# Expert products with the terms of the high part of the rows first, and a later wait for the low part

## The diff under test

`up` is split into a high function (two terms that need only `xh`) and a low one (the term with `xl`). In a further block TensorE waits for the rounding of the rows, issues the six high terms of the first three of eight column groups, then waits for `xl`, issues the three low terms and goes on. `up` itself issues the low term after the two high ones in group 0 and ahead of them in the other groups; the first blocks' waits are unchanged. `down` waits for `hth`, issues the four high terms of the first half, then waits for `htl` and issues the two low terms; its second half has high terms and then low terms. The number of products is unchanged. One wait is added for each `down`, and one for each further block's `up`.

```diff
-            def up(q, s, ks, last=None):
+            def up_high(q, s, k):
+                x, w = slice(k * P, (k + 1) * P), slice(k * 2 * FF, (k + 1) * 2 * FF)
+                nc.tensor.matmul(G_P[q], xh[q][:, x], gh[s][:, w], start=(k == 0), stop=False)
+                return nc.tensor.matmul(G_P[q], xh[q][:, x], gl[s][:, w], start=False, stop=(k == KC - 1))
+
+            def up_low(q, s, k):
+                x, w = slice(k * P, (k + 1) * P), slice(k * 2 * FF, (k + 1) * 2 * FF)
+                nc.tensor.matmul(G_P[q], xl[q][:, x], gh[s][:, w], start=False, stop=False)
+
+            def up(q, s, ks):
                 for k in ks:
-                    x, w = slice(k * P, (k + 1) * P), slice(k * 2 * FF, (k + 1) * 2 * FF)
-                    nc.tensor.matmul(G_P[q], xh[q][:, x], gh[s][:, w], start=(k == 0), stop=False)
-                    nc.tensor.matmul(G_P[q], xl[q][:, x], gh[s][:, w], start=False, stop=False)
-                    last = nc.tensor.matmul(G_P[q], xh[q][:, x], gl[s][:, w], start=False, stop=(k == KC - 1))
+                    if k:
+                        up_low(q, s, k)
+                    last = up_high(q, s, k)
+                    if not k:
+                        up_low(q, s, k)
                 if k == KC - 1:
                     last.then_inc(upped, 1)
 
             def down(b, s):
-                wait_at(pe, h_split, b + 2, g)
+                wait_at(pe, h_rounded, b + 1, g)
                 wait_at(pe, y_read, b + 1, g)
                 for h in range(NH):
+                    o = Y_P[:, h * HALF:(h + 1) * HALF]
                     for f in range(FF // P):
                         x, w = slice(f * P, (f + 1) * P), slice(f * D + h * HALF, f * D + (h + 1) * HALF)
-                        o = Y_P[:, h * HALF:(h + 1) * HALF]
                         nc.tensor.matmul(o, hth[:, x], dh[s][:, w], start=(f == 0), stop=False)
-                        nc.tensor.matmul(o, htl[:, x], dh[s][:, w], start=False, stop=False)
-                        last = nc.tensor.matmul(o, hth[:, x], dl[s][:, w], start=False, stop=(f == 1))
+                        nc.tensor.matmul(o, hth[:, x], dl[s][:, w], start=False, stop=False)
+                    if h == 0:
+                        wait_at(pe, h_split, b + 2, g)
+                    for f in range(FF // P):
+                        x, w = slice(f * P, (f + 1) * P), slice(f * D + h * HALF, f * D + (h + 1) * HALF)
+                        last = nc.tensor.matmul(o, htl[:, x], dh[s][:, w], start=False, stop=(f == 1))
                 last.then_inc(downed, 1)
 
...
                             flip_hidden(bj)
+                            wait_at(pe, x_rounded, bj + 2, g)
+                            for k in range(3):
+                                up_high(2, s, k)
                             wait_at(pe, x_split, bj + 2, g)
-                            up(2, s, range(KC))
+                            for k in range(3):
+                                up_low(2, s, k)
+                            up(2, s, range(3, KC))
```

## The computation

```python
def moe_ffn(h, w_router, b_router, w_e_gate, w_e_up, w_e_down, w_s_gate, w_s_up, w_s_down):
    ...
    def expert_block(acc, blk):          # 128 token places of one expert
        tok, g, e = blk
        xb = xt[tok]
        hb = jax.nn.silu(xb @ w_e_gate[e]) * (xb @ w_e_up[e])
        yb = (hb @ w_e_down[e]) * g[:, None].astype(xb.dtype)
        return acc.at[tok].add(yb), None
```

## The kernel as it stood

| what | value |
|---|---|
| time, median of 3 runs (lowest, highest) | 1938.21 us (1933.86, 1942.78) |
| the profiled execution's own time, and its span | 1942.04 us, 1940.4 us |
| mean granted TensorE clock | 0.978 of full speed |
| busy share of the span: TensorE, VectorE, ScalarE, GpSimd | 94%, 69%, 44%, 44% |
| loop over the experts, 831 to 1789 us: TensorE busy | 921.87 of 958.00 us |
| the same: VectorE, ScalarE busy | 676.95 us, 611.16 us |
| the same: busy share of the 16 DMA engines in five stretches | 0.89, 0.90, 0.92, 0.88, 0.85 |
| products of `up` in the loop | 3 lines, 776 each: 97 blocks of 8 |
| products of `down` | 3 lines, 392 each: 98 blocks of 4 |

### Profiler output for the unedited kernel

How to read it: one execution, slowest core, us unless ns; L and a number is a source line. 1 busy time by engine, 2 the same in 40 slices (tenths; PEclk the granted TensorE clock), 3 DMA queues, 4 the chain that set the end, 5 groups by cost and what they waited for, 6 DMA issues and landing times.

```text
span 1940.4 us, 32560 instructions
## 1 busy us (share of the span) xinstructions
PE 1825.1 (94%) x8372; PEld 1481.7 (76%) x8373; DVE 1331.3 (69%) x1552; ACT 860.8 (44%) x1044; POOL 861.2 (44%) x683
## 2 busy tenths in 40 slices
PE   4999999998899997899999999999999999999897
PEld 2788888876788766677878788787787787787786
DVE  6199999923865238877666867866667867666464
ACT  4100101024511123166656766665667756666564
POOL 3456767753564575244343343433433433443000
PEclk8999999998999999899999999999999999999999
DMA  3541112221233213589788999989889989886532
GB/s 112 179 139 45 45 52 76 97 92 71 92 130 125 87 54 115 192 291 335 234 268 253 322 273 298 303 273 306 265 252 294 316 250 308 274 256 196 183 133 84
DMA packets 114246, 372.29 MB, mean 192 GB/s; under 512 B 23968, under 2 KB 33312, under 8 KB 106016
## 3 DMA queue, kind: packets, MB, share of 16 engines
q1 hardware_dynamic: 83296, 293.88, 42.1%
q0 software_dynamic: 28608, 69.55, 16.0%
q10 hardware_dynamic: 2304, 8.39, 1.1%
HBM read 327.65 MB, written 82.10 MB: 211 GB/s over the span
## 4 chain that ended last, share of the span: by engine, by line
PE 57%; issue 11%; ACT 10%; DVE 9%; DMA 5%; ACTq 3%; POOL 2%; DVEq 1%; POOLq 0%; SPq 0%
PE bank L119 10%; PE bank L120 10%; PE bank L121 10%; ACT gu_hi L1339 5%; PE bank L1057 4%; PE bank L1059 4%; PE bank L1058 4%; ACTq L499 2%; ACT dn_hi L1343 2%; PE bank L1070 2%; PE bank L1072 2%; PE bank L1071 2%; DVE xl L1686 2%; DMA xg<-h_rows,cur 2%; DMA dn_raw<-in_w_dn 2%
## 5 line engine op out<-in xcount | busy, mean ns | idle before, releaser
L119 PE MATMUL bank<-x_hi,w_hi 128*128 128x512 f32 x832 | 330.9, 398 | 24.1 <-DVE x_lo L185 15.7
L789 POOL DMA_INDIRECT acc_rows<-y,cur x98 | 188.6, 1924 | 349.6 <-ACT y L1335 327.6
L1057 PE MATMUL bank<-gu_hi,xh 128*128 128x512 f32 x776 | 316.3, 408 | 14.4 <-DVE xl L1686 14.4
L120 PE MATMUL bank<-x_lo,w_hi 128*128 128x512 f32 x832 | 327.1, 393 | 0.0
L121 PE MATMUL bank<-x_hi,w_lo 128*128 128x512 f32 x832 | 326.6, 393 | 0.0
L1703 DVE TENSOR_TENSOR gu_lo<-gu_raw,gu_hi 128x1024 fp32r<-128x1024 f32 x260 | 307.1, 1222 | 22.9 <-ACT gu_hi L1339 21.2
L1059 PE MATMUL bank<-gu_lo,xh 128*128 128x512 f32 x776 | 303.8, 392 | 0.0
L1058 PE MATMUL bank<-gu_hi,xl 128*128 128x512 f32 x776 | 303.2, 391 | 0.0
L1474 DVE SCALAR_TENSOR_TENSOR bank<-a_buf,c_w_dw,bank 128x1024 f32<-128x1024 f32 x232 | 276.8, 1282 | 0.0
L1339 ACT CAST gu_hi<-gu_raw 128x1024 fp32r<-128x1024 f32 x260 | 259.9, 1053 | 0.0
L119 PEld LDWEIGHTS bank<-x_hi,w_hi 128*128 128x128 f32 x832 | 158.3, 190 | 61.9 <-issue 20.2
(11 more groups left out here) (279 smaller groups left out, 3019.8 us busy)
## 6 DMA issues: line engine op xcount, KB each, us to landing
gu_raw<-in_w_gu SPq DMA_DIRECT2D x256, 512.0 KB
dn_raw<-in_w_dn SPq DMA_DIRECT2D x64, 1024.0 KB
w_raw<-in_w_mix SPq DMA_DIRECT2D x60, 512.0 KB, 3.4
acc_rows<-zeros SPq DMA_DIRECT2D x18, 512.0 KB, 5.7
acc_t<-acc_rows SPq DMA_DIRECT2D x16, 512.0 KB, 6.1
res<-in_x SPq DMA_DIRECT2D x8, 512.0 KB, 7.2
ga_d<-stage ACTq DMA_DIRECT2D x8, 512.0 KB, 2.6
gb_d<-stage ACTq DMA_DIRECT2D x8, 512.0 KB, 2.6
```

The lines of the kernel that those rows point to most:

```text
L119: nc.tensor.matmul(o, wh[:, cols], x_hi[:, k, t], start=(i == 0), stop=False)
L120: nc.tensor.matmul(o, wh[:, cols], x_lo[:, k, t], start=False, stop=False)
L1057: nc.tensor.matmul(G_P[q], xh[q][:, x], gh[s][:, w], start=(k == 0), stop=False)
```

## Expected

The prediction took TensorE to set the pace in the loop over the experts, busy 921.87 of 958.00 us. It summed 1938.2 - 14.4 (xl) - 3 (htl) + 4 (given back) = 1924.8, so 1925 us, range 1915 to 1936 us.

## Timing with the edit

Faster: a run takes 0.77% less time than it did.

The changed kernel takes 1924.01 us (six runs, 1920.07 to 1928.48) against 1939.59 us before (six runs): a ratio of 0.9923, 95% interval 0.9907 to 0.9939. The same program, run once more later beside its own runs of before, gave 1927.40 against 1937.41 us: 0.9945, interval 0.9932 to 0.9959. So it is faster by 10 to 16 us. The profiled execution took 1920.07 us, with a span of 1918.4 us. It is the fastest of its six, and the profile of before, at 1942.04 us, lies near the slowest of its own, so the two traces differ by more than the medians do.

A forecast was written before the change was run, and what follows sets the result against it.

The forecast's parts named there:

- The wait for xl goes whole, 14.4 us: In front of a further block's first product, TensorE's 14.4 us idle in 26 places disappears, covered by six high terms.
- Half of the wait for htl in front of `down` is saved, 3 us: In front of down, four high terms win back half of TensorE's 5.7 us idle in 6 places, some 3 us.
- 4 us are given back, in front of transfers of rows: In the expert loop, time saved shortly ahead of gathered-row transfers is waited there; an estimated 4 us is lost again.
- Waits that are met cost next to nothing: Between products, added waits already met cost next to nothing; down's first product already follows a wait at usual 0.22 us spacing.
- the rival: 131 added waits between products each break the stream by 0.22 us, costing 29 us; kernel near 1947 us; chance 0.06 slower.

## Afterwards

### Why the prediction was right in its time, and where its terms were wrong

Main cause of the outcome: in a further block TensorE no longer waits for the low part of the rows (xl) in front of its first product. With that dependence taken away by itself (the low terms there multiplied xh in place of xl, the order of the terms was as before), the kernel fell from 1937.02 to 1929.81 us; with the new order but all waits in front it took 1937.38. The rest of the gain comes only when the same block's `down` is freed of htl as well: 1922.76 us against 1937.41. The predicted 1925 us met the measured 1924.01 (1927.40 when run again), but through two wrong sizes that nearly cancel; that the number came so close is luck.

- *The wait for xl goes whole, 14.4 us.* The mechanism was right: the six products that need only the high part cover it in every further block. The size was not. The list of waits counts idle time from the modelled end of a row; between starts of rows the stall was 21.0 us, and 0.2 us are left.
- *Half of the wait for htl in front of `down` is saved, 3 us.* For the downs of first blocks that fits: the gaps in front of them fell from 7.7 to 5.3 us. But with the new `down` alone the kernel took 1940.92 against 1937.02 us: what is won there is waited again at the next dependence. The term stood in the sum for the wrong reason. What the new `down` is good for is the further block's own `down`: with the new `up` and the old `down` its gaps went from 0 to 6.7 us and the kernel took 1931.26 us; with that one `down` freed of htl it took 1922.76.
- *4 us are given back, in front of transfers of rows.* This step failed. TensorE waits 13.7 us for gathered rows before and 12.6 after, so the transfers took back nothing that shows. The gaps at the gathered rows of the further blocks were 1.4 us less in one trace of the changed program and 1.5 more in the other. In these two traces 9.5 to 10 us came back elsewhere. At the further block's `down` it was 3.1 to 3.2 us: between xl and htl VectorE has 4.87 us of work in nearly every further block, which the old start of `up` hid, and now `down` waits for the last split of its weights in that work. At the flip of the next expert's rows it was 4.6 to 4.8 us, and there TensorE's own sequencer is late: it had just read the next expert's plan, and both waits in front of the flip had been met for 1.8 us or more in the first trace. At `hid` it was 1.8 to 2.0 us, where the list of waits names VectorE's `hid` (0.6 us before, 2.8 and 2.4 after).
- *Waits that are met cost next to nothing.* True in a running stream: the rival, 131 added waits that break the stream by 0.22 us each and cost 29 us, did not come, and with all of them added but none of the old waits freed the kernel took 1937.38 us against 1937.02. It is not true once the stream has run dry (last section). Where the wait stands counts too: with the new `down` alone, its wait for htl behind four products, the gaps at the flip of the next expert's rows grew from 0.5 to 2.3 us; with the new order throughout and all waits in front they were 0.4.

### What to carry to other kernels

Price a stall of TensorE by the starts of the rows on both sides, less the usual spacing, and not by the idle time of the list, which here left out a third. Before counting a removed wait as won, look for the next dependence in the same block that the wait had been hiding, and how much slack it has: in 29 of the 33 further blocks of the kernel before `down` had 0.76 to 0.84 us of slack for htl, and in one of them the change brought the first product of `up` 0.91 us earlier. Where a gap names no data, look whether the engine's own sequencer was still at register work; that held 5 us here. Parts of a change need not add up: `up` alone gave 0.37%, `down` alone lost 0.15%, both together gave 0.55 to 0.77%.

### What the runs showed of the hardware that was not expected

A wait that is already met does cost time when it stands behind the one that holds TensorE. (A wait here is `wait_at`, which also counts up one semaphore.) Behind the end of xl, with a single wait, the first product of the kernel before starts 0.15 us later (median of 26 places). With the change of up alone, `down` is held by htl and has one more wait behind that: 0.30 us (19 places). With the whole change, the `down` of a further block starts 0.47 and 0.45 us (medians of the 14 and 15 places in two traces where it is at least 0.08 us late) behind VectorE's last split of its weights, with two waits behind that for the weights. One such place in the timeline of the changed kernel; the split ends at 1136.41 + 1.22 = 1137.63 and `down` starts at 1138.08:

```profile
1136.41 1.22 DVE L1727 TENSOR_TENSOR dn_lo<-dn_raw,dn_hi 128x1024 fp32r<-128x1024 f32 x1
...
1138.05 0.19 PEld L1080 LDWEIGHTS bank<-dn_hi,hth 128*128 128x128 f32 x1 [0.43 <-issue]
1138.08 0.47 PE L1080 MATMUL bank<-dn_hi,hth 128*128 128x512 f32 x1
```

So each wait costs about 0.15 us there. The steps of TensorE's sequencer in the two traces bear it out: here its three waits begin at 1137.67, 1137.82 and 1137.97 us, and over the 29 places the distance is 0.15 us (median; 0.15 to 0.20). In all 29 the first wait, for the weights, is passed 0.03 us after its semaphore changed, while those behind it had been met for 3.8 us or more; so it is the weights that hold this `down`. In the kernel with the new `up` and only this `down` freed of htl it is the same in 16 places, which is why 3.6 us of gaps were left. The two met waits take 0.30 us in each place, and `down` comes 0.08 to 0.33 us late there; whether it helps to put the wait for the weights last was not tried.

The second thing is the granted clock. Around pauses TensorE ran for stretches at the lower of its two levels, 1.2 GHz, and products then came 0.43 us apart. The kernel before, around two pauses of 1.37 us (gathered rows) and 1.30 us (htl), by its timeline:

```profile
1322.02 1.06 PE L1045 MATMUL bank<-ident,xg 128*128 128x128 f32 x8 [1.37 <-DMA xg<-h_rows,cur]
1324.39 0.76 PE L1070 MATMUL bank<-dn_hi,hth 128*128 128x512 f32 x1 [1.30 <-DVE htl L1690]
1324.95 0.63 PE L1071 MATMUL bank<-dn_hi,htl 128*128 128x512 f32 x1
1325.37 0.63 PE L1072 MATMUL bank<-dn_lo,hth 128*128 128x512 f32 x1
```

and the windows of that stretch (us; busy time and instructions of TensorE's products, its weight loads, VectorE, ScalarE and GpSimd; granted clock, DMA share, GB/s):

```profile
1323.50:1330.30 6.80, 5.91 (x15) 4.67 (x16) 5.97 (x9) 5.33 (x8) 0.00 (x0) 0.50 1.01 372
```

At a spacing of 0.43 instead of 0.2275 us, 6.8 us at that level cost about 3.2 us. In the loop it was 20.5 us before, but 6.8 and 13.7 us in two traces of the changed program, and 10.2 us with the new order and all the old waits. So the clock is part of the scatter between executions, and that the change itself saves time through it is not shown.
